# A two-layer decoder step: sliding-window values in the turned-key, key and value buffers, head roots taken within the attention, and the last two inputs of the output product taken last

### Which function is being tuned?

```python
# per layer; h = rms_norm(x); 4 heads of each kind
o_a = rms_norm(gated_delta_rule(q, k, v, g, beta, s0), a_norm_w) * silu(a_z)      # heads A, 128 wide
o_b = combine_by_denominator(lses, outs)    # heads B: windows (128,1), (512,4), (2048,16) over a cache of 2048 rows
o_c = rms_norm((softmax1 - lam * softmax2) @ v, c_norm_w) * (1.0 - lam_init)      # heads C: paged cache of 2048 rows
x = x + concat([o_a, o_b, o_c], axis=-1) @ w_out
```

### What was edited?

- The window values of B lie in other buffers: blocks 8 and 9 in the two `kt` buffers, free once the last scores are taken, blocks 10 to 13 in the four key slots, 14 and 15 in two value slots. Their loads wait for those buffers.
- Both loads of `w_out` weights are issued behind all 16 value blocks; before, the first was issued behind block 11.
- The root for the A heads is taken at step 21, and their four reciprocals and products at steps 23, 26, 30 and 35, not behind the 46 steps.
- Squares, sums, roots and reciprocals of C run within the B values (sums behind sample 4), not behind the copies into `hT`.
- `w_out` takes inputs 0 to 3, 6 and 7 of its first two column tiles, then waits for B (`pv_out`), then takes 4 and 5. Its PSUM banks go in another order.
- The constants and both inputs `x` are counted on one semaphore.

```diff
@@ -336,21 +337,33 @@
                 return step // 2, step % 2
             return 8 + (step - 16) // 3, (step - 16) % 3
 
+        def b_home(m):
+
+            if m < 4 or 10 <= m < 14:
+                return "keys", (m + (2 if m < 4 else 0)) % 4
+            return ("turned", m - 8) if m in (8, 9) else ("values", m % 4 if m < 8 else m - 14)
+
         def b_values(m):
 
-            return (k_rows_in[:, (m + 2) % 4], v_in[:, m % 4])[m // 4 % 2]
+            home, slot = b_home(m)
+            if home == "turned":
+                return kt[:, slot].rearrange("p a n -> p (a n)").rearrange("p (r c) -> p r c", r=4)
+            return k_rows_in[:, slot] if home == "keys" else v_in[:, slot]
 
         def b_name(m):
 
-            return f"bv_in{m % 4}" if m // 4 % 2 else f"bk_in{(m + 2) % 4}"
+            home, slot = b_home(m)
+            return {"keys": f"bk_in{slot}", "turned": "kt_in", "values": f"bv_in{slot}"}[home]
 
         def b_values_in(l, m):
 
-            if m // 4 % 2:
-                return s[f"bv_in{m % 4}"], (l * 2 + m // 8 + 1) * 16
-            slot = (m + 2) % 4
+            home, slot = b_home(m)
+            if home == "turned":
+                return s["kt_in"], (l + 1) * 32
+            if home == "values":
+                return s[f"bv_in{slot}"], (l * (2 if slot < 2 else 1) + (2 if m > 8 else 1)) * 16
             chunks = (CH_B + RING - 1 - slot) // RING
-            return s[f"bk_in{slot}"], l * (64 * chunks + 32) + 64 * chunks + 16 * (m // 8 + 1)
+            return s[f"bk_in{slot}"], l * (64 * chunks + 32) + 64 * chunks + (32 if m > 8 else 16)
 
         def b_keys_in(l, m):
 
@@ -524,18 +537,19 @@
                         sp.wait_ge(s["k_free"], k_seen(l, CH_K + m))
                     elif m < 8:
                         sp.wait_ge(s["v_free"], l * 48 + CH_C + m - 3)
+                    elif m < 10:
+                        sp.wait_ge(s["ks_mm"], l * CH_K + CH_K + m - 7)
                     else:
-                        sp.wait_ge(s["v_free"], l * 48 + CH_C + m - 7 + RING)
+                        sp.wait_ge(s["v_free"], l * 48 + CH_C + m - 9 + RING)
                     alone(sp)
                     rows = A["cache_win_v"][ds(l, 1), b].rearrange("l p h d -> (l p) (h d)")
                     if part == 0:
                         ld(b_values(m), rows[1536:2048].rearrange("(p r) c -> p r c", r=4), b_name(m))
                     else:
                         ld(b_values(m)[0:96], rows[0:1536].rearrange("(a r) c -> a r c", r=16)[:, 0:4, :], b_name(m))
-                    if m == 11:
-                        sp.wait_ge(s["ppt_mm"], l * 16 + 16)
-                        load_wide(l, "w_out", 0, 0)
-                load_wide(l, "w_out", 256, 1)
+                sp.wait_ge(s["ppt_mm"], l * 16 + 16)
+                for slot in range(2):
+                    load_wide(l, "w_out", slot * 256, slot)
                 for slot in range(2):
 
                     sp.wait_ge(s["out_done"], l * 8 + 2 + 2 * slot)
@@ -1179,29 +1192,31 @@
                         mm.then_inc(s["v_free"], 1)
                     if b == 1:
                         turn_sums(0, 2)
+                    if b == 4:
+                        square_sums(l * 14 + 12, 0, C("blk64"), sq2, 6)
+                        square_sums(l * 14 + 12, 1, C("blk64"), sq2, 0)
+                pe.wait_ge(s["gsqrt"], l * 14 + 16)
                 row_groups(6, lambda i: pv_b[:, i, :], lambda i: i // 4, 3)
                 turn_sums(1, 3)
 
             def w_out(l):
 
-                def part(o, ks):
+                def part(o, ks, last=True):
                     for k in ks:
                         at = 256 * k + 128 * (o % 2)
                         for h in range(2):
-                            mm = pe.matmul(half(2 * (o % 4), h), wslot[:, o // 2 % 2, at:at + 128],
-                                           hT[:, k, h * HALF:(h + 1) * HALF], start=k == 0, stop=k == KD - 1)
-                    if ks[-1] == KD - 1:
+                            mm = pe.matmul(half(OUT_BANK[o % 4], h), wslot[:, o // 2 % 2, at:at + 128],
+                                           hT[:, k, h * HALF:(h + 1) * HALF], start=k == 0, stop=last and k == ks[-1])
+                    if last:
                         mm.then_inc(s["out_done"], 1)
 
+                pe.wait_ge(s["gdone"], l * 14 + 16)
+                pe.wait_ge(s["w_loaded0"], (l * 33 + 19 + 1) * 32)
+                for o in range(2):
+                    part(o, (0, 1, 2, 3, 6, 7), False)
                 pe.wait_ge(s["pv_out"], l * 2 + 2)
-                pe.wait_ge(s["w_loaded0"], (l * 33 + 19 + 1) * 32)
-                part(0, range(6))
-                for u in range(2):
-                    square_sums(l * 14 + 12, u, C("blk64"), sq2, 4)
-                part(1, range(6))
-                pe.wait_ge(s["gdone"], l * 14 + 16)
                 for o in range(2):
-                    part(o, range(6, KD))
+                    part(o, (4, 5))
                 for o in range(2, 8):
                     pe.wait_ge(s[f"w_loaded{o // 2 % 2}"], (l * 33 + 19 + o // 4 + 1) * 32)
                     if o >= 4:
@@ -1474,6 +1489,9 @@
                         i = (n - 6) // 3
                         act.wait_ge(s["gmm"], l * 14 + 8 + i + 3)
                         copy(rn4[:, i, 0:SEQ], ps[:, 3, :]).then_inc(s["gsqrt"], 1)
+                    if n == 21:
+                        act.drain()
+                        act.activation(rn4[:, :, :], rn4[:, :, :], ACT.Sqrt, bias=eps, scale=1.0 / DK).then_inc(s["d_root"], 1)
                     if n in (17, 33):
                         exp_c(n // 16 - 1)
                     if n in (28, 36):
@@ -1488,13 +1506,18 @@
                 act.wait_ge(s["b_log"], l + 1)
                 act.activation(b_s[:, :], b_s[:, :], ACT.Exp, bias=b_mx[:, 1:2], accum_out=b_mx[:, 2:3])\
                     .then_inc(s["b_exp"], 1)
-                act.activation(rn4[:, :, :], rn4[:, :, :], ACT.Sqrt, bias=eps, scale=1.0 / DK).then_inc(s["d_root"], 1)
                 act.wait_ge(s["pt_mm"], l * 3 + 3)
                 copy(b_pt[:, 0:4, :], flat[:, 3072:3584].rearrange("p (k n) -> p k n", k=4))
                 copy(b_pt[0:96, 4:8, :], flat[0:96, 3584:4096].rearrange("p (k n) -> p k n", k=4))
                 copy(b_pt[0:NS, 8, :], ps[0:NS, 4, 0:128]).then_inc(s["pt_sb"], 1)
                 act.wait_ge(s["pv_mm"], l * 4 + 1)
                 copy(row_sums, ps[:, 2, :]).then_inc(s["pv_sb"], 1)
+                act.wait_ge(s["pv_out"], l * 2 + 1)
+                alone(act)
+                for u in range(2):
+                    square_of(l * 14 + 12, u, hT[:, 6 + u, :], sq2)
+                for u in range(2):
+                    root_of(l * 14 + 12, u, rn4, 1.0 / 64, 6 - 6 * u)
                 act.wait_ge(s["v_free"], l * 48 + 40 + RING)
                 copy(pv_b[:, 0:4, :], flat[:, 0:1024].rearrange("p (b n) -> p b n", b=4))
                 act.wait_ge(s["v_free"], l * 48 + 48 + RING)
@@ -1524,11 +1547,6 @@
                 chunk(l, 3, False)
                 sample_chunk(l)
                 attention(l)
-                act.wait_ge(s["pv_out"], l * 2 + 2)
-                for u in range(2):
-                    square_of(l * 14 + 12, u, hT[:, 6 + u, :], sq2)
-                for u in range(2):
-                    root_of(l * 14 + 12, u, rn4, 1.0 / 64, 4)
                 for o in range(8):
                     square(l * 3 + 2, o, o, "x_out", l * 8 + o + 1)
                 norm(l * 3 + 2)
@@ -2118,6 +2136,8 @@
                         logits(8, n)
                     if n in (16, 32):
                         max_c(n // 16 - 1)
+                    if n in (23, 26, 30, 35):
+                        norm_a((23, 26, 30, 35).index(n))
                     if n in (18, 34):
                         comb_c(n // 16 - 1)
                     if n >= 3:
@@ -2132,12 +2152,12 @@
                 dve.drain()
                 dve.wait_ge(s["pt_mm"], l * 3 + 2)
                 dve.tensor_scalar(b_diag, C("ident"), b_mx[:, 3:4], None, ALU.mult).then_inc(s["b_max"], 1)
-                for i in range(2):
-                    norm_a(i)
                 dve.wait_ge(s["pv_mm"], l * 4 + 2)
                 heads_out(6, 2)
-                for i in range(2, 4):
-                    norm_a(i)
+                for u in range(2):
+                    inverse_root(l * 14 + 12, u, rn4)
+                    o = hT[:, 6 + u, :]
+                    stt(o, o, cnorm, rn4[:, u, :], ALU.mult, ALU.mult).then_inc(s["gdone"], 1)
                 dve.wait_ge(s["pv_mm"], l * 4 + 4)
                 heads_out(4, 3)
 
@@ -2172,16 +2192,12 @@
                 sample_chunk(l)
 
                 attention(l)
-                for u in range(2):
-                    inverse_root(l * 14 + 12, u, rn4)
-                    o = hT[:, 6 + u, :]
-                    stt(o, o, cnorm, rn4[:, u, :], ALU.mult, ALU.mult).then_inc(s["gdone"], 1)
                 dve.drain()
```

(20 more changed lines are left out.)

### What did one profiled run look like?

How to read it: one execution, slowest core, us unless ns; L and a number is a source line. 1 busy time by engine, 2 the same in 40 slices (tenths; PEclk the granted TensorE clock), 3 DMA queues, 4 the chain that set the end, 5 groups by cost and what they waited for, 6 DMA issues and landing times.

```text
span 3305.6 us, 45920 instructions
## 1 busy us (share of the span) xinstructions
PE 2995.1 (91%) x16542; PEld 2434.1 (74%) x16542; DVE 1525.8 (46%) x2818; ACT 666.2 (20%) x1261; POOL 172.0 (5%) x201
## 2 busy tenths in 40 slices
PE   4999999997788789999979999999878978899996
PEld 3888877877765468888768888788776655688885
DVE  4444445335554444445354453453455543544544
ACT  1111001223264211110011100122343541111000
POOL 2000000000032000000000000000002310000000
PEclk7999999998899889999989999999888988899998
DMA  6432122220068623222232312222104684233121
GB/s 150 116 83 81 57 84 60 67 80 0 29 193 239 182 77 89 76 75 59 71 104 76 88 49 83 69 68 63 55 0 137 204 231 121 64 82 83 52 80 62
DMA packets 365169, 301.07 MB, mean 91 GB/s; under 512 B 20946, under 2 KB 336556, under 8 KB 364850
## 3 DMA queue, kind: packets, MB, share of 16 engines
q1 hardware_dynamic: 340060, 213.88, 23.3%
q0 software_dynamic: 24960, 85.21, 8.2%
HBM read 287.20 MB, written 14.45 MB: 91 GB/s over the span
## 4 chain that ended last, share of the span: by engine, by line
PE 83%; DVE 6%; ACT 3%; DMA 2%; issue 2%; DVEq 1%; SPq 1%; ACTq 0%; POOL 0%; POOLq 0%
PE banks L673 30%; PE banks L729 17%; PE banks L785 13%; PE banks L696 5%; PE banks L1191 4%; PE banks L639 3%; PE banks L859 2%; PE banks L867 1%; PE banks L871 1%; DMA arena<-in_cache_win_v 1%; PE banks L1026 1%; PE banks L1090 1%; DVE normed_or_mixed L1606 1%; DMA arena<-in_cache_v,layer_cache_rows 1%; ACT weight_slots L1454 1%
## 5 line engine op out<-in xcount | busy, mean ns | idle before, releaser
L785 PE MATMUL banks<-normed_or_mixed,weight_slots 128*128 128x272 f32 x1792 | 418.3, 396 | 10.5 <-DVE normed_or_mixed L1606 10.5
L785 PEld LDWEIGHTS banks<-normed_or_mixed,weight_slots 128*128 128x128 f32 x1792 | 344.3, 192 | 82.8 <-DVE normed_or_mixed L1606 11.9
L673 PE MATMUL banks<-arena 128*128 128x272 f32 x1408 | 347.6, 402 | 15.4 <-DVE arena L1631 15.4
L673 PE MATMUL banks<-normed_or_mixed,arena 128*128 128x272 f32 x1408 | 337.1, 393 | 0.0
L673 PEld LDWEIGHTS banks<-arena 128*128 128x128 f32 x1408 | 274.6, 195 | 75.3 <-DVE arena L1631 17.7
L673 PEld LDWEIGHTS banks<-normed_or_mixed,arena 128*128 128x128 f32 x1408 | 268.1, 190 | 54.5
L1251 ACT ACTIVATE hidden_or_projected<-banks 128x1024 f32<-128x1024 f32 (+4 forms) x160 | 137.1, 864 | 226.9 <-PE banks L639 148.0
L729 PE MATMUL banks<-hidden_or_projected,keys_values_by_token 128*128 128x272 f32 x704 | 177.0, 393 | 0.0
L729 PE MATMUL banks<-hidden_or_projected,weight_slots 128*128 128x272 f32 x704 | 169.2, 393 | 0.0
L729 PE MATMUL banks<-arena,keys_values_by_token 128*128 128x272 f32 x704 | 169.2, 393 | 0.0
L639 PE MATMUL banks<-constants,hidden_or_projected 128*128 128x128 f32 (+2 forms) x880 | 133.3, 303 | 27.7 <-DMA hidden_or_projected<-in_x_sample 11.9
(11 more groups left out here) (371 smaller groups left out, 4348.7 us busy)
## 6 DMA issues: line engine op xcount, KB each, us to landing
weight_slots<-in_w_down SPq DMA_DIRECT2D x128, 256.0 KB
weight_slots<-in_w_in SPq DMA_DIRECT2D x28, 1024.0 KB
keys_values_by_token<-in_w_gate SPq DMA_DIRECT2D x48, 512.0 KB, 5.0
keys_values_by_token<-in_w_up SPq DMA_DIRECT2D x48, 512.0 KB, 5.2
weight_slots<-in_w_gate SPq DMA_DIRECT2D x40, 512.0 KB, 4.9
weight_slots<-in_w_up SPq DMA_DIRECT2D x40, 512.0 KB, 5.1
hidden_or_projected<-in_cache_win_k SPq DMA_DIRECT2D x112, 128.0 KB, 4.3
weight_slots<-in_w_down SPq DMA_DIRECT2D x64, 192.0 KB
```

Of the source, the lines that this page charges most:

```text
L673: mm = pe.matmul(ps[:, bank, 0:HALF], weights[:, k, :], acts[:, k, :], start=first and k == 0, stop=k == 3, skip_group_check=True)
L785: mm = pe.matmul(half(bank + 2 * u, h), wslot[:, slot, at:at + 128], hT[:, k, h * HALF:(h + 1) * HALF], start=k == 0, stop=k == KD - 1)
```

### How long did it take before?

| | |
|---|---|
| time, median of 3 runs | 3308.28 us (3301.86 to 3313.04) |
| the profiled execution: its time, its span | 3307.32 us, 3305.6 us |
| TensorE busy | 2995.1 us, 91% |
| VectorE, ScalarE, GpSimd busy | 1525.8, 666.2, 172.0 us |
| mean granted TensorE clock | 0.941 |
| chain that ended last, by engine | PE 83%, DVE 6%, ACT 3%, DMA 2% |
| DMA over the span | 301.07 MB, mean 91 GB/s |

### What happened to the run time?

New time over old: 0.9967, so close to no change.

The kernel after takes 3299.43 us (median of 20 runs) against 3309.07 us before (20 runs in the same comparison): the ratio is 0.9967, 95% interval 0.9961 to 0.9973. It is faster by 0.33% by the ratio, and by 9.6 us (0.29%) by the medians, about half of the 19 us forecast. The medians take in one far longer execution of each kernel (4077.19 us before, 5874.28 us after), which hardly moves them. The profiled execution took 3296.06 us.

The account below looks back on a forecast made before the run. Behind the 46 steps TensorE was taken to wait for window values, not be the limit. Saving 13.7 us a layer, less 4 us added in the steps: 3308.3 - 2 x (13.7 - 4) = 3289 us, range 3278 to 3302.

Parts of the forecast that it names:

- TensorE waits for window values behind the steps, and earlier loads without weights between them start the product about 9 us sooner: Behind the 46 steps: value blocks asked for earlier, no weights between; output product begins about 9 us sooner in each layer.
- the estimate: Window values behind the steps: blocks 4 to 15 (5.5 MB) gapless from about 1102 at 288 GB/s, ending at 1121 to 1122.
- The sum of the end: Behind the steps: earlier product start, the product's 4.8 us and the 0.96 us in front, together 13.7 us a layer off.
- 0.96 us: Time directly in front of the output product, claimed to go along with the 4.8 us.
- The gap of 4.8 us in the product goes: Output product: 4.8 us of C sums, roots and waiting for two reciprocals among its first matmuls disappears.
- The C chain, about 10 us from its sums, just fits beside the last values: Behind the steps: new C chain, about 10 us from sample 4's sums, just fits beside the last window values.
- The A work in the steps costs 4 us a layer, as most falls into idle time of VectorE: Within the steps: added root, table loads, reciprocals and products mostly fall into VectorE's idle time; 4 us a layer allowed.
- The strongest way to the other side: all 22 us of A work on the chain: Within the steps: all A work delays scores to weights and gathers; steps grow 22 us, about 3325 us; slower given 0.06.

### Why was the prediction half right: the end gave more, the steps took three times what was allowed?

The main cause of the measured outcome: behind the attention steps the change takes 18.5 and 16.0 us off the two layers, and the A heads' root and reciprocals, put into the steps, take most of it back. With that A work put back behind the steps the kernel took 3284.4 us, 26.1 us less than the kernel before, where the kernel after (3299.4 us) was 9.6 us below it; moved alone into the kernel before, it cost 19.5 us (3330.0 against 3310.6 us).

That the time still lay within the stated 3278 to 3302 us is in part luck: the steps cost 10.1 and 7.7 us a layer more than the forecast had, and the end gave 4.8 and 2.3 us more.

Point by point:

- **TensorE waits for window values behind the steps, and earlier loads without weights between them start the product about 9 us sooner.** Right. From the first B weight to the product it took 34.2 and 34.9 us before, 24.6 and 27.4 us after, 9.6 and 7.5 us less. Not all of it is waiting: TensorE's waits for the values were 6.4 us in layer 0 and went to none, and its granted clock in this stretch rose from 0.70 to 0.92. New value buffers and load order alone gave 27.4 and 27.3 us. The last value came 19.96 us behind the first B weight, where the estimate came to about 18 us: it took 288 GB/s, and 274 were measured, with the DMA engines 98% busy. (The sum of the end was put at 13.7 us; its own terms, 9, 4.8 and 0.96 us, make 14.8, by which the forecast would be about 3287 us.)
- **The gap of 4.8 us in the product goes.** Right, but a term was missing: the product became 8.9 and 8.5 us shorter, not 4.8. The other 4 us are TensorE's granted clock. Some 3.1 us of them lie right behind the last 3.16 us of the gap: before, the clock was 0.55 in the 6.8 us that followed it and 16 matmuls took 6.77 us; after, it is 1.00 in that part and they take 3.67 us. About 0.9 us lie in the 48 matmuls ahead of that. With the C roots and the product's order changed alone the clock there was 1.00 too and the product 60.4 us long; with the values alone, which leaves the gap, 0.94 and 68.4 us. So the gap within the product, not the waiting ahead of it, cost this clock.
- **The C chain, about 10 us from its sums, just fits beside the last values.** Right. It took 10.7 us, from the first sum at 1132.46 to the end of the last C product at 1143.16, and the output product started at 1143.40, so with hardly anything to spare: with VectorE's A work ahead of it again it no longer fits, and the product waits 2.42 us.
- **The A work in the steps costs 4 us a layer, as most falls into idle time of VectorE.** This is the step that failed. The steps grew by 14.1 and 11.7 us. The move alone made them 10.7 and 11.2 us longer and took nothing off behind them, since the end there was set by the window values. The idle time counted for it was not free: it was VectorE's and ScalarE's wait for each other in the prompt's softmax, a chain TensorE already waited for. ScalarE's root and two table loads (4.7 us) stood ahead of that chain's exponentials, and TensorE's wait for the rows rose from 0.41 to 5.30 us; the matmuls that followed ran at half speed (8 in 1.91 us, before in 1.04), which makes 6.0 us. Against the kernel with all of that work put back, the steps of layer 0 were 13.6 us longer: 7.6 us of it are waits for softmax rows and copies, and 5.7 us are the same matmuls at a lower clock (95.67 us busy at 0.85, against 89.97 us at 0.91). The reciprocals of steps 26 and 30 delayed it by 2.6 to 3.1 and 1.4 us; those of steps 23 and 35 cost at most 0.5 us.
- **The strongest way to the other side: all 22 us of A work on the chain.** By the move alone half of them were (11 us a layer), and the waits for gathered values did not grow.

Sum: forecast 2 x (13.7 - 4) = 19.4 us; in the traces 18.5 - 14.1 = 4.4 and 16.0 - 11.7 = 4.3 us, together 8.7, with 9.6 us by the medians. The rest of that lies outside the mixing parts or in the scatter between executions.

Left open: with the new value buffers the steps of layer 1 were 2.7 to 4.1 us longer even without the A work (189.2 and 190.6 us against 186.5), spread over steps 28 to 40, and those of layer 0 were not. One execution each doesn't tell whether that is theirs. And 2.7 us of the kernel after come at step 44 of layer 0, where the granted clock was 0.50 from 1105.0 to 1111.8; with the A work moved alone it was 1.00 there and nothing was lost. What made the clock fall there is not shown.

### What carries over to other kernels?

Idle time of an engine is free only if nothing that another engine waits for stands behind the new work in program order; ask for each place which wait of the busy engine ends on this one, and how much it already is. Of four equal reciprocals two cost next to nothing and two cost up to 3 us, by their place alone. And a part of a change that pays nothing by itself (here the A work, whose old place was off the path while the values came) is found by putting it back alone; that would have given some 15 us more here.

### What did the runs show of the hardware?

- A gap of 3.16 us in front of a run of matmuls cost nearly as much again behind it: the granted clock was 0.55 in the next 6.8 us and then 1.00, and the first 16 matmuls took 6.77 us where they took 3.67 without the gap. In the kernel before, the 20.8 us ahead of the product had a granted clock of 0.60 (levels of 1.2 and 2.4 GHz), but with this stretch 6.8 us shorter the product took 68.4 us, against 68.6.
- Two table loads of 1.28 us stood around a root between exponentials in every kernel that had it at step 21. By the Trainium skill, ScalarE: Activation LUTs, "Table sets: the hidden batching unit", an exponential and a root lie in different sets, and each change between them is a load; the trace agrees. The same page of the Trainium skill, "What ACT_TABLE_LOAD costs", gives 1283 ns for a load and about 1380 ns of drain, 2.66 us for a switch. Here the load is 1.28 us, and the next ACTIVATE starts 1.30 us behind the start of the load (991.25 to 992.55, 994.67 to 995.97); the second part doesn't show in this case's rows, and the measurement decides.
